# A hybrid decoder trunk on eight cores: the order of the first stage's loads and of its memory queries

**Trace summary.** How to read it: one execution, slowest core, us unless ns; L and a number is a source line. 1 busy time by engine, 2 the same in 40 slices (tenths; PEclk the granted TensorE clock), 3 DMA queues, 4 the chain that set the end, 5 groups by cost and what they waited for, 6 DMA issues and landing times.

```text
span 2993.6 us, 49482 instructions; the slowest of 8 cores (2921.3 to 2993.6 us)
## 1 busy us (share of the span) xinstructions
PE 2852.3 (95%) x18852; PEld 1786.5 (60%) x18852; DVE 975.8 (33%) x2115; ACT 479.0 (16%) x1420; POOL 426.3 (14%) x754
## 2 busy tenths in 40 slices
PE   4999999999999999999998787899999999999997
PEld 1556666666666666666664444566666666666664
DVE  1324435341302113131245457664121121312216
ACT  2212202100010000000223333330000001000013
POOL 0013311000000100001004555500001000000000
PEclk8999999999999999999999998999999999999999
DMA  8465457344272643416133432624425334162513
GB/s 193 82 110 89 77 69 128 59 78 91 56 129 49 127 71 65 77 29 113 22 65 52 75 51 32 107 50 80 76 43 100 70 74 77 25 122 43 99 29 120
DMA packets 80860, 232.44 MB, mean 78 GB/s; under 512 B 11680, under 2 KB 26592, under 8 KB 80608
## 3 DMA queue, kind: packets, MB, share of 16 engines
q0 software_dynamic: 60624, 204.79, 39.8%
q1 hardware_dynamic: 20000, 24.41, 2.8%
HBM read 424.80 MB, written 11.11 MB: 146 GB/s over the span
## 4 chain that ended last, share of the span: by engine, by line
PE 90%; DVE 3%; issue 2%; DMA 2%; ACT 1%; POOL 1%; SPq 1%; DVEq 0%; ACTq 0%; POOLq 0%
PE bank L669 87%; DMA sbe_rx<-xe 1%; PE bank L789 1%; ACT sbe_rc L859 1%; POOL sbe_rc L1292 1%; DVE sb_st L1046 1%; DVE bank L1042 1%; DVE sb_st L1025 0%; DVE sbe_rx L1025 0%; SPq L1305 0%; PE bank L733 0%; SPq L1312 0%; DVE sbe_rx L1028 0%; ACT sbe_rn L859 0%; DVE sbe_rc L1025 0%
## 5 line engine op out<-in xcount | busy, mean ns | idle before, releaser
L669 PE MATMUL bank<-sbe_ra,sbe_rs 128*128 128x364 bf16 (+2 forms) x5840 | 974.1, 318 | 8.6 <-ACT sbe_ra L859 5.9
L669 PE MATMUL bank<-sbe_rb,sbe_rs 128*128 128x364 bf16 (+1 forms) x4608 | 775.4, 322 | 4.8 <-DMA sbe_rs<-attn_w_in 4.3
L669 PEld LDWEIGHTS bank<-sbe_ra,sbe_rs 128*128 128x128 bf16 x5840 | 569.6, 98 | 341.8 <-issue 25.8
L669 PEld LDWEIGHTS bank<-sbe_rb,sbe_rs 128*128 128x128 bf16 x4608 | 454.0, 99 | 273.3 <-issue 19.5
L1025 DVE TENSOR_TENSOR sbe_rx<-sbe_rx,bank 128x364 f32<-128x364 f32 (+1 forms) x768 | 407.2, 531 | 421.5 <-PE bank L669 413.1
L859 ACT ACTIVATE sbe_rc<-bank 128x364 f32<-128x364 f32 (+5 forms) x332 | 154.1, 466 | 1863.4 <-PE bank L669 1863.4
L669 PE MATMUL bank<-sbe_rb,sbe_rc 128*128 128x364 bf16 (+2 forms) x2048 | 362.2, 318 | 0.0
L669 PE MATMUL bank<-sbe_ra,sbe_rc 128*128 128x364 bf16 (+2 forms) x1888 | 342.5, 317 | 0.0
L1025 DVE TENSOR_TENSOR sbe_rb<-sbe_rc,bank 128x364 bf16<-128x364 f32 (+2 forms) x180 | 90.2, 507 | 576.7 <-PE bank L669 570.1
L669 PEld LDWEIGHTS bank<-sbe_rb,sbe_rc 128*128 128x128 bf16 x2048 | 200.2, 98 | 116.0 <-issue 0.4
L1025 DVE TENSOR_TENSOR sbe_ra<-sbe_rc,bank 128x364 bf16<-128x364 f32 x132 | 70.2, 532 | 578.3 <-PE bank L669 578.3
(11 more groups left out here) (135 smaller groups left out, 1307.8 us busy)
## 6 DMA issues: line engine op xcount, KB each, us to landing
sbe_rs<-w_down POOLq DMA_DIRECT2D x55, 512.0 KB, 5.8
sbe_rs<-w_gate POOLq DMA_DIRECT2D x46, 512.0 KB, 7.2
sbe_rs<-w_up POOLq DMA_DIRECT2D x41, 512.0 KB, 8.0
sbe_rs<-conv_w_in POOLq DMA_DIRECT2D x37, 512.0 KB, 9.1
sbe_rc<-w_gate POOLq DMA_DIRECT2D x28, 512.0 KB, 8.5
sbe_rc<-w_up POOLq DMA_DIRECT2D x28, 512.0 KB, 7.3
sbe_rc<-w_down POOLq DMA_DIRECT2D x22, 512.0 KB, 6.4
sbe_rs<-w_out_a POOLq DMA_DIRECT2D x32, 320.0 KB, 4.2
```

What stands on the lines that cost most here:

```text
L669: i = e.matmul(out, lhsT=lhs(k), rhs=rhs(k), start=k == 0, stop=k == n - 1)
```

**Timings so far.**

| | before |
| --- | --- |
| time, median of 3 | 2994.4 us (2992.62 to 2994.47) |
| the profiled execution: time, span | 2995.33 us, 2993.6 us |
| spans of even cores (0, 2, 4, 6) | 2990.3, 2993.6, 2992.9, 2989.4 us |
| spans of odd cores (1, 3, 5, 7) | 2922.8, 2921.3, 2926.8, 2925.1 us |
| TensorE (PE) busy | 2852.3 us, 95% of the span |
| VectorE, ScalarE, GpSimd busy | 33%, 16%, 14% |
| chain that ended last | PE 90%, VectorE 3%, issue 2%, DMA 2% |

**Reference program.**

```python
def rmsnorm(x, g):
    xf = x.astype(jnp.float32)
    r = lax.rsqrt(jnp.mean(xf * xf, axis=-1, keepdims=True) + EPS)
    return (xf * r).astype(x.dtype) * g
...
def conv_mixer(h, conv_prev, mk, mv, w_in, w_conv, w_out):
    t = h.shape[1]
    z = h @ w_in
    b = z[..., :TOKEN_WIDTH]
    c = z[..., TOKEN_WIDTH:2 * TOKEN_WIDTH]
    u = z[..., 2 * TOKEN_WIDTH:3 * TOKEN_WIDTH]
    qm = z[..., 3 * TOKEN_WIDTH:]
    ext = jnp.concatenate([conv_prev, c * u], axis=1)
    conv = sum(w_conv[k] * ext[:, k:k + t] for k in range(CONV_WIDTH))
    tok = b * conv
    out = jnp.concatenate([tok, cross_attention(qm, mk, mv)], axis=-1) @ w_out
    return out, ext[:, -(CONV_WIDTH - 1):]
```

**Change tried.** The plan does the memory queries of tiles 0 and 1, and the norms of all three tiles, ahead of the first convolution block. Tile x0 is asked for ahead of the gains `gvec`; tile 1 is asked for once part 2 of tile 0 has landed, tile 2 once part 2 of tile 1 has. Weight blocks 1 to 7 each wait for a named part of x.

```diff
+AFTER_X = [(0, 1), (0, 3), (1, 1), (1, 3), (2, 0), (2, 1), (2, 3)]
...
     norm_now(("n0", 0))
     p.step("cbegin", 0)
-    for ti in range(3):
-        for h in range(4):
-            p.dense(("qm", ti, h), 16, ("cin", 36 + h))
-        if ti < 2:
-            norm_now(("n0", ti + 1))
-        conv_tile(0, ti)
+    for h in range(2):
+        p.dense(("qm", 0, h), 16, ("cin", 36 + h))
+    norm_now(("n0", 1))
+    for h in range(2, 4):
+        p.dense(("qm", 0, h), 16, ("cin", 36 + h))
+    for h in range(4):
+        p.dense(("qm", 1, h), 16, ("cin", 36 + h))
+    norm_now(("n0", 2))
+    conv_tile(0, 0)
+    conv_tile(0, 1)
+    for h in range(4):
+        p.dense(("qm", 2, h), 16, ("cin", 36 + h))
+    conv_tile(0, 2)
     p.step("cend", 0)
...
                 if qi >= NQ:
                     q.wait_ge(("w", p.queue[qi - NQ]))
-                if qi in range(2, 7):
-                    q.wait_ge(("x", 0, 3))
+                if 0 < qi <= len(AFTER_X):
+                    q.wait_ge(("x",) + AFTER_X[qi - 1])
...
                 if kind == "start":
+                    xload(0)
                     done(e.dma_start(out=gvec[:], in_=gvec_d.rearrange("p (a b) -> p a b", a=7)), "gvec", ("gvec",), 16)
-                    xload(0)
+                    q.wait_ge(("x", 0, 2))
+                    xload(1)
                     done(e.dma_start(out=convw[:], in_=convw_d.rearrange("p (a b) -> p a b", a=12)), "convw", ("convw",), 16)
                     if even:
                         done(e.dma_start(out=sT, in_=sconv.rearrange("p (a b) -> p a b", a=12)), "sT", ("sT",), 16)
-                    xload(1)
+                    q.wait_ge(("x", 1, 2))
                     xload(2)
```

**Outcome.** The kernel needs nearly the same time, 0.39% less.

The kernel now takes 2982.6 us where it took 2994.3 us: 11.7 us less, a ratio of 0.9961 with a 95% interval of 0.9945 to 0.9976. The times so compared lie at 2981.4 to 2983.2 us, and before at 2992.6 to 2994.5 us.

The account below looks back on a forecast made before the run. It took the DMA engines to bound the first 100 us, the convolution starting near 69 to 70 as before; 73.3 us after it become 56 to 57, 17 less, one off for stalls: 2978 us, range 2972 to 2986.

Parts of the forecast that it names:

- The reason that the forecast gave: First stage, even cores: work placed ahead of the first convolution fills the wait for loads; 17 us less, one off for stalls.
- What is gained is the work placed ahead: Before the first convolution: tile 1's 64 queries fill the wait, leaving 352 matmuls after it; 17 us less.
- tile 1 would land in the forties: Loads of x: tile 1's last part, landing at 67.3 us before, should land in the forties.
- The DMA engines are the bound: First 100 us: DMA engines are full until about 73 us, share 1.02 to 70, then 0.29.
- the first convolution starts 2.3 us after tile 2 has landed: First convolution: starts near 69 to 70 us, as before, with the old kernel's 2.3 us between landing and start.
- its allowance for gaps: Load chain: small gaps move tile 2's landing from near 64 to near 67 us.
- From the start of the first convolution to the end of block 1: After the first convolution starts: 73.3 us become 56 to 57, from 352 matmuls at 0.153 us plus the low clock.
- a low clock after a pause: TensorE's 352 matmuls: some 2 to 3 us added to their 54 us for clock levels of 0.50 and 0.81.
- The danger of gaps between the links of the chain: Load chain: waits idle the DMA engines, tile 2 lands at 87, time about 2997 us; chance of slower 0.04.
- Two readings behind the forecast: Old profile: even cores end 64 us behind odd ones; TensorE nearly idle in tile 2's norm, 89.0 to 96.3 us.

**Why the time was right and the reason wrong.**

The measured time, 2982.6 us, lies inside the forecast range of 2972 to 2986, near its slower end; the forecast itself was 2978. The reason that the forecast gave does not hold, and its sum came near by luck as well: it put the start of the first convolution too early and the stretch behind it too long (below), and on core 2, from whose rows it was worked out, the errors cancel. There the end of convolution block 1, which is a point 352 matmuls behind the start of the first convolution, was forecast near 126 us and came at 126.0; in the mean of the even cores it came at 127.7, where it was 141.3 before.

**The main cause.** The kernel got faster because weight blocks no longer crowd out tile 1 of x. Before, eight blocks of 0.5 MB were asked for together at 30.3 us, and tile 1's last part, asked for at 26.3, landed at 67.3. With only the waits of the weight blocks on parts of x put into the old kernel, tile 1 is complete at 41.2 us and the kernel takes 2983.6 to 2984.0 us, against 2991.8 to 2994.4 before: 9 to 10 us, where the whole change gives 11.7. SyncE's new order and its own waits on top of that gave nothing measurable (2985.3 us with the old order of the work). The Trainium skill's page "DMA: Bandwidth & Descriptors", section "Queues, rings and completion order", states that each DMA engine takes turns between the queues for which it has work. This case agrees as far as it goes: SyncE's transfer of x and GpSimd's blocks are on two queues, and x is slow in the stretch in which many blocks are out. How the two shared the engines, packet by packet, was not measured.

**"What is gained is the work placed ahead" of the first convolution: wrong as a cause.** With the new order of the work alone, and the old loads, the kernel takes 3000.1 to 3000.7 us, slower than before, because two query groups that used to run before tile 1 landed (still 66.3 us) now wait behind it. On top of the loads the order is worth some 3 to 4 us (block 1 of the convolution ends 3.7 us earlier on the even cores). Without it TensorE waits for held-back weight blocks, 3.5 us on core 2, and the 304 matmuls that follow the norm of tile 2 take 1.7 us longer there at a lower clock; how much of the 3.7 us each accounts for on the other cores was not worked out. The forecast took it for granted, without a price, that tile 1 would land in the forties (it did, at 43.3 us on core 2). That was the step that mattered.

**"The DMA engines are the bound", and the first convolution starts 2.3 us after tile 2 has landed: half right.** Tile 2 lands at 64.5 us on core 2, and 64 was the forecast before its allowance for gaps. But it is not what the convolution waits for: the queries of tile 1 end no earlier (at 64.5 on core 2, at 67.9 on core 0, where tile 2 had landed at 64.0), and then the norm of tile 2 takes 7 us in one piece, as ScalarE squares for it while TensorE only sums. The 2.3 us were read from the kernel before, for a norm of which twelve of the 16 chunks were already summed while the last part was on its way; here all 16 come after the queries. So the first convolution starts at 71.6 to 75.3 us on the even cores, 73.5 in the mean, where 69 to 70 was forecast. This is the term that was mis-sized. With the squares and sums spread among four groups of matmuls the kernel takes 2977.2 us, the time that was forecast for the change itself.

**From the start of the first convolution to the end of block 1: right but for the clock.** 73.1 us were to become 56 to 57, and became 54.2 in the mean of the even cores (54.05 us for the 352 matmuls on core 2, or 0.154 us each). The 2 to 3 us that the forecast allowed for a low clock after a pause did not come: the clock was 0.50 while the norm was summed, from 68.7 to 71.9, and 1.00 from the first of the 352 matmuls on. The sum is 18.9 us less in this stretch, 5.2 us lost by the later start, and about 1 us gone in the 2850 us behind it, which leaves the 12 us measured. Where that last microsecond goes was not followed.

**The danger of gaps between the links of the chain: didn't come.** The DMA engines stay full to 60 us (a share of 0.97 to 1.05 in each 10 us from 10 on), and tile 2 landed at 64.5 and not at 87.

**Two readings behind the forecast were off, and changed little.** The even cores were 67 us behind the odd ones, not 64 (2993.6 against 2926.8 for the slowest of each, 2991.6 against 2924.0 in the mean). And TensorE was not "nearly idle" during the old norm of tile 2: from 89.0 to 96.3 it was busy for 5.0 of 7.3 us, with the sums, while ScalarE squared for 6.8.

**What to carry to other kernels.**

When a transfer on the path is late, look first at what else was asked for in the same microseconds: here, holding back bytes that were needed later brought the needed ones some 25 us sooner. Once the loads are out of the way the stage is a serial run of work, and whatever makes the busiest engine wait in it for another engine's small steps (here a norm of 7 us) counts, until it is spread among that engine's own work (which here cost 4 to 5 us less). Two halves of a change that are made together are priced apart: here one alone gives most of the gain, and the other alone loses.

**What was not expected of the hardware.**

The same transfer, a part of x of 0.73 MB, took very different times from its issue to its landing: on core 2 from 9.7 to 40.9 us before (the 40.9 is tile 1's last part) and from 8.5 to 21.9 us after. And with tile 1 and tile 2 asked for back to back on one queue, tile 1 still landed at 41 us: a long line behind a transfer on its own queue did it no harm that these runs show, while eight blocks on the other queue cost it some 25 us.
